# Prompt attention of a hybrid decoder step: two attention stages in one, paired compressed products, embedding products in an earlier stage

## The chip, the cores and the metric

One core of one Trainium2 chip. The time is device microseconds from the start of the program to its end; three runs of the kernel before gave 4402.3 to 4407.4, median 4404.5 us. The engines are TensorE (PE; its weight loads stand as PEld), VectorE (DVE), ScalarE (ACT), GpSimd (POOL) and SyncE (SP), whose queue issues most transfers. Each runs its own instruction stream in order and waits for the others by semaphores.

## The reference

One step of a four-layer decoder: 512 prompt tokens, and eight sample rows with 2048 past tokens each. Layers 0 and 3 mix tokens by sparse attention, layer 1 by RWKV-7, layer 2 by a convolution; a feed-forward part follows each. All is in f32. Of the sparse attention only the prompt's part is touched:

```python
q = rmsnorm(h @ w_q)                       # 16 heads of 64; k, v in 4 groups
kc, vc = compress(rows, pe, w1, w2, gain)  # 31 compressed keys and values a group;
                                           # hid = part + sum(pe * w1), silu, @ w2
s = q . kc * scale                         # compressed branch, q without rotary
p_cmp = masked_softmax(s, cmp_end <= t)
o_cmp = p_cmp @ vc
# selection and window branch: rotary q and k, causal softmax over all 512 tokens
# (8 blocks of 64, 16 may be chosen, so all are; the window is 512)
o = g[0] * o_cmp + g[1] * o_sel + g[2] * o_win
```

## The kernel before

The program is a list of stages, each with its own block of engine programs and tiles; a barrier stands between two stages, so no engine enters a stage before all have left the one before. `nsa_stage` runs for layers 0 and 3. Its prompt part has these stages:

- `nsa_project` (not touched) leaves queries, keys, values and gates of all tokens in `proj`, four tiles of 128 tokens, and a fifth with the sample rows. It also loads w1, w2 and pe_emb.
- `nsa_heads` (L1845). VectorE ropes one tile after the other into two buffers `qr` (L1975 to L1978), so tile 2 waits until tile 0's queries have been turned (L1973). TensorE turns, per tile, 8 blocks of plain queries, 8 of roped ones and 8 of doubled keys (L1910); ScalarE copies each group of 8 out (L1928). GpSimd doubles the keys (L1955). Last come the sample rows: rope, gather by GpSimd into `qs`, which lies in the memory of `oT` (L1963), 16 small transposes (L1919), four copies. SP stores the rows to HBM meanwhile (L1878 to L1891).
- `nsa_compress_prompt` (L1989). SP reads those rows back in another order as `seg`, in eight transfers (L2016). TensorE multiplies w1 by the position embedding (L2023; 2 x 16 products of one column, accumulated), ScalarE copies the result to `bias` (L2057). Then TensorE turns `seg` (L2029), multiplies by w1 (L2038) and w2 (L2044); the rest is a chain of short steps up to `kcT` (L2076), which holds each compressed key twice, in lanes 0 to 63 and 64 to 127.
- `nsa_attend_compressed` (L2103). Per tile and head one product of 64 rows, in lanes 0 to 63 for an even head and 64 to 127 for an odd one (L2129), then on VectorE `below_max` (addition of the mask, maximum, subtraction, L2149 to L2153), on ScalarE the exponential (L2137), on VectorE `weights` (L2162 to L2167: mask, sum, reciprocal, gate). The result is `pc`.
- `nsa_attend_causal` (L2183). 32 units (t, g, br): tile, key group, branch; four heads each. The function `order` writes one order that TensorE, ScalarE and VectorE all follow: scores of a unit stand two units ahead of its jobs. For each head: score (TensorE, four banks `bs`, L2260), mask and maximum (VectorE, L2374, L2378), exponential (ScalarE, L2318). For each unit GpSimd scales the probabilities (L2343). A job is one block of 128 keys, or the compressed block (b = -1, first job of every other unit): four transposes into one of two banks `bt` (L2273), a copy by VectorE or ScalarE in turn (L2393, L2331), and two jobs later the product with the values into `bo` (L2291). VectorE collects finished groups into `oT` (L2365).

A product of f32 operands appears as two instructions in the trace, a transpose as one. The DVE chain of semaphores (`chain.link`) makes VectorE wait for its own last result.

Of the kernel before, what the change touches and what calls it, by code (L numbers as in the profile page):

```python
# [1844 lines left out]
def nsa_heads(core, j, proj, qnT, qrT, kT, qblk, oT, tables):  # L1845
# [5 lines left out]
    stored = core.sig("nsh_stored")  # L1851
    cos, sin, _gq, _gk = tables
    NTT = NT + 1
    with ExitStack() as inner:
# [134 lines left out]
def nsa_compress_prompt(core, j, w1, w2, pe_emb, bias, g0, kcT, vc):  # L1989
# [3 lines left out]
    names = ("b", "b_done", "tr", "tr_done", "h", "h_done", "o", "v_done", "sq", "ss", "rt", "kn", "t", "t_done")  # L1993
    sg = {n: core.sig("ncp_" + n) for n in names}
    in_ = core.sig("ncp_in")
    with ExitStack() as inner:
# [23 lines left out]
        def _(pe):  # L2020
            for s in range(2):
                for i in range(CMP_LP):
                    mm = pe.matmul(bank[:, 4, s:s + 1], w1[:, s, i, :], pe_emb[:, s, i:i + 1],  # L2023
                                   start=(i == 0), stop=(i == CMP_LP - 1))
            mm.then_inc(sg["b"].sem, 1)
# [77 lines left out]
def nsa_attend_compressed(core, proj, qnT, kcT, pc):  # L2103

    nc, io = core.nc, core.io
    names = ("s", "smax", "exp")
    sg = {n: core.sig("nac_" + n) for n in names}
    in_ = core.sig("nac_in")
    with ExitStack() as inner:
        sb, ps = tiles(core, inner)  # L2110
        madd, mone = sb("madd", [P, NT, NC_P]), sb("mone", [P, NT, NC_P])
        mx, den = [sb(f"mx{u}", [P, 2, HP]) for u in range(2)], [sb(f"den{u}", [P, 2, HP]) for u in range(2)]
        bank = ps("bank", [P, 8, 512])
        block = inner.enter_context(nc.Block())

        def at(n, c):
            return sg[n].sem, sg[n].at(c)

        @block.sync
        def _(sync):  # L2120
            sync.dma_start(madd[:], io["c_cmp_add"]).then_inc(in_.sem, 16)
            sync.dma_start(mone[:], io["c_cmp_one"]).then_inc(in_.sem, 16)

        @block.tensor
        def _(pe):
            for t in range(NT):
                for h in range(NH):
                    d = slice(64 * (h % 2), 64 * (h % 2) + 64)
                    mm = pe.matmul(bank[:, 2 * t + h % 2, (h // 2) * 32:(h // 2) * 32 + NC_P],  # L2129
                                   qnT[d, h // 2, P * t:P * t + P], kcT[d, h // HG, :], start=True, stop=True)  # L2130
                mm.then_inc(sg["s"].sem, 1)

        @block.scalar
        def _(act):
            for t in range(NT):
                act.wait_ge(*at("smax", t + 1))
                act.activation(pc[:, t], pc[:, t], ACT.Exp).then_inc(sg["exp"].sem, 1)  # L2137

        @block.vector
        def _(dve):  # L2140
            chain = Chain(core, dve, "dve_chain")
            dve.wait_ge(in_.sem, in_.at(32))

            def below_max(t):
                Sf = pc[:, t].rearrange("p e h c -> p (e h) c")
                mxf = mx[t % 2][:].rearrange("p e h -> p (e h)")
                dve.wait_ge(*at("s", t + 1))
                for e in range(2):
                    ins = dve.tensor_tensor(pc[:, t, e], bank[:, 2 * t + e, 0:256].rearrange("p (h c) -> p h c", c=32)  # L2149
                                            [:, :, 0:NC_P], madd[:, t:t + 1, :].broadcast_to([P, HP, NC_P]), ALU.add)  # L2150
                    chain.link(ins)
# [19 lines left out]
            for t in range(NT):  # L2171
                if t + 1 < NT:
                    below_max(t + 1)
                weights(t)
            chain.close()

    in_.close(32)
    for n in names:
        sg[n].close(NT)
# [1053 lines left out]
```

## Time and profile before

| | |
|---|---|
| median of three runs | 4404.5 us |
| the profiled execution, its span | 4396.4 us |
| TensorE busy | 3804.6 us, 87% |
| VectorE busy | 1645.6 us, 37% |
| ScalarE busy | 1207.5 us, 27% |
| GpSimd busy | 885.3 us, 20% |

The page gives for the profiled execution its span, from the first instruction to the last; the time of a run holds what lies around it as well. A busy share is an average over many stages, and what a change in one of them does is read from that stage's stretch. The granted clock of TensorE is given as a share of 2.4 GHz; 0.50 is its lower level, 1.2 GHz, and a number between the two is a mean over time at either.

The prompt's stages of layer 0 lie at 159 to 424 us of the span, those of layer 3 at 3266 to 3528.

### The profile page before, as it was taken

How to read it: one execution, taken by the hardware profiler on the slowest of the kernel's cores; microseconds unless marked ns; L12 is line 12 of the kernel's file. 1: busy time of each engine (PE TensorE's matmuls, PEld its weight loads, DVE VectorE, ACT ScalarE, POOL GpSimd, SP SyncE). 2: the span in 40 equal slices, each digit the busy share in tenths (PEclk: the TensorE clock that was granted, in tenths of full speed). 3: DMA queues.
4: the chain of work that ended last, by engine and by line, in shares of the span. 5: the costliest groups of instructions: out<-in, count | busy, mean ns of one | idle time of the engine just before them, and what ended most of it. 6: DMA issues, size and time to landing. Idle time of an engine off the chain costs nothing. (4 is left out here: it accounts for less than half of the span.)

```text
span 4396.4 us, 83683 instructions
## 1 busy us (share of the span) xinstructions
PE 3804.6 (87%) x34068; PEld 3371.7 (77%) x34068; DVE 1645.6 (37%) x2510; ACT 1207.5 (27%) x1997; POOL 885.3 (20%) x720
## 2 busy tenths in 40 slices
PE   8788997699979936987999887999888979849999
PEld 7753785599978726877999856999876468639999
DVE  3586002233330275434332584332366700113332
ACT  3354112133210211222331243331234511113321
POOL 0334000033210012213331001332031410003330
PEclk9779998799989957988999998999987989969999
DMA  4201554422322110011222301223330056452222
GB/s 148 111 3 40 193 191 161 152 86 91 99 74 72 53 42 25 3 55 60 91 94 92 83 31 53 91 91 97 111 138 5 1 188 195 157 178 82 91 97 85
DMA packets 177115, 407.89 MB, mean 93 GB/s; under 512 B 38674, under 2 KB 95092, under 8 KB 175724
## 3 DMA queue, kind: packets, MB, share of 16 engines
q1 hardware_dynamic: 158388, 375.65, 25.7%
q10 hardware_dynamic: 13824, 16.78, 1.2%
q0 software_dynamic: 4672, 12.18, 0.8%
q8 instruction: 170, 2.79, 0.3%
q14 instruction: 61, 0.50, 0.0%
HBM read 387.89 MB, written 33.39 MB: 96 GB/s over the span
## 5 line engine op out<-in xcount | busy, mean ns | idle before, releaser
L252 PE MATMUL acc<-h_hi,ffn_w_lo 128*128 128x260 f32 x2816 | 800.1, 284 | 23.0 <-DVE ffn_w_lo L236 23.0
L252 PE MATMUL acc<-h_lo,ffn_w_hi 128*128 128x260 f32 x2816 | 802.9, 285 | 0.0
L252 PE MATMUL acc<-h_hi,ffn_w_hi 128*128 128x260 f32 x2816 | 799.1, 284 | 0.0
L231 ACT ACTIVATE ffn_w_hi<-ffn_w_raw 128x1024 fp32r<-128x1024 f32 (+1 forms) x240 | 275.1, 1146 | 1032.1 <-PE acc L252 1032.1
L252 PEld LDWEIGHTS acc<-h_hi,ffn_w_lo 128*128 128x128 f32 x2816 | 536.4, 190 | 25.6 <-DVE ffn_w_lo L236 25.6
L252 PEld LDWEIGHTS acc<-h_hi,ffn_w_hi 128*128 128x128 f32 x2816 | 535.3, 190 | 0.0
L252 PEld LDWEIGHTS acc<-h_lo,ffn_w_hi 128*128 128x128 f32 x2816 | 533.5, 189 | 0.0
L2536 PE MATMUL bh<-pages,cmp_w 128*128 128x256 f32 x2048 | 459.1, 384 | 47.8 <-DMA pages<-in_cache_kT 47.8
L236 DVE TENSOR_TENSOR ffn_w_lo<-ffn_w_raw,ffn_w_hi 128x1024 fp32r<-128x1024 f32 (+1 forms) x240 | 347.7, 1449 | 408.1 <-ACT ffn_w_hi L231 408.1
L2536 PEld LDWEIGHTS bh<-pages,cmp_w 128*128 128x128 f32 x2048 | 388.3, 192 | 110.5 <-DMA pages<-in_cache_kT 48.7
L252 PE MATMUL acc<-gu_lo,ffn_w_hi 128*128 128x260 f32 x1408 | 399.3, 284 | 0.0
L252 PE MATMUL acc<-gu_hi,ffn_w_hi 128*128 128x260 f32 x1408 | 398.3, 283 | 0.0
L252 PE MATMUL acc<-gu_hi,ffn_w_lo 128*128 128x260 f32 x1408 | 397.7, 282 | 0.0
L252 PEld LDWEIGHTS acc<-gu_hi,ffn_w_lo 128*128 128x128 f32 x1408 | 265.5, 189 | 0.0
L252 PEld LDWEIGHTS acc<-gu_hi,ffn_w_hi 128*128 128x128 f32 x1408 | 265.2, 188 | 0.0
L252 PEld LDWEIGHTS acc<-gu_lo,ffn_w_hi 128*128 128x128 f32 x1408 | 264.9, 188 | 0.0
L408 POOL TENSOR_TENSOR silu<-silu,std 128x520 f32<-128x520 f32 x88 | 141.4, 1607 | 429.0 <-ACT silu L341 429.0
L2609 DVE TENSOR_REDUCE ss<-sq 127x4 f32<-127x256 f32 x16 | 6.7, 420 | 545.9 <-ACT sq L2560 545.9
L461 PE MATMUL acc<-mixed,w 128*128 128x260 f32 x768 | 170.5, 386 | 20.2 <-DVE mixed L882 20.2
L413 POOL TENSOR_TENSOR gu_lo<-full,gu_hi 128x520 f32 x88 | 184.2, 2093 | 15.9 <-POOL gu_hi L411 15.9
L2343 POOL TENSOR_TENSOR pr<-pr,coef 128x512 f32<-128x512 f32 (+3 forms) x64 | 148.5, 2320 | 180.5 <-DVE coef L2359 180.5
L461 PEld LDWEIGHTS acc<-mixed,w 128*128 128x128 f32 x768 | 147.6, 192 | 43.5 <-issue 20.9
(481 smaller groups left out, 6807.5 us busy)
## 6 DMA issues: line engine op xcount, KB each, us to landing
pages<-in_cache_kT SPq DMA_DIRECT2D x240, 384.0 KB, 3.8
ffn_w_raw<-in_w_gu SPq DMA_DIRECT2D x176, 512.0 KB, 3.4
ffn_w_raw<-in_w_down SPq DMA_DIRECT2D x64, 704.0 KB, 4.0
out_win_sample<-in_cache_win SPq DMA_DIRECT2D x2, 8176.0 KB
w<-in_rwkv_rkv SPq DMA_DIRECT2D x24, 512.0 KB, 3.2
conv_w_raw<-in_conv_w SPq DMA_DIRECT2D x24, 512.0 KB, 3.4
oT<-in_nsa_w_in SPq DMA_DIRECT2D x8, 1304.0 KB, 6.3
nsa_w_raw<-in_nsa_w_in SPq DMA_DIRECT2D x8, 1304.0 KB
```

The costliest lines, as they stand in the source:

```text
L231: act.activation(self.hi[u][:, 0:kn, 0:width], self.raw[u][:, 0:kn, 0:width], ACT.Copy).then_inc(self.hi_ready.sem, 1)
L236: eng.tensor_tensor(self.lo[u][:, 0:kn, 0:width], self.raw[u][:, 0:kn, 0:width], self.hi[u][:, 0:kn, 0:width].bitcast(F32), ALU.subtract). ...
L252: mm = pe.matmul(out[:, a, 0:HALF], w[u][:, k, :], h[:, k0 + k, cols], start=(first and k == 0 and i == 0), stop=(last and k == kn - 1 and ...
L408: pool.tensor_tensor(silu[u][:, :], silu[u][:, :], std[:, :], ALU.mult).then_inc(silu_scaled.sem, 1)
L413: pool.tensor_tensor(lo, full[u][:, :], hi.bitcast(F32), ALU.subtract).then_inc(gu_done.sem, 1)
L461: mm = pe.matmul(acc[u][:, a, 0:HALF], slots[u][:, k, :], src[:, k, a * HALF:(a + 1) * HALF], start=(k == 0), stop=(k == K - 1))
L2343: pool.tensor_tensor(x, x, coef[u % 2][:, :].rearrange("p (h o) -> p h o", o=1) .broadcast_to([P, HG, P * (t + 1)]), ALU.mult).then_inc(sg ...
L2536: mm = pe.matmul(o[:, :, 1 - r:1 - r + NSEG_S].rearrange("p g (pg n) -> p g pg n", n=8), w1[:, s, i, :], x[:, s, 2 * gp:2 * gp + 2, lp], s ...
L2609: dve.tensor_reduce(ss[:], sq[:], AXX, ALU.add).then_inc(sg["ss"].sem, 1)
```

## The change

- The embedding products and the copy to `bias` move from `nsa_compress_prompt` to the beginning of TensorE's and ScalarE's programs in `nsa_heads`. They use bank 7, so the fourth group of transposes (n = 3) waits until the copy is done.
- `qs` gets a tile of its own. `qnT` now lies in the memory of `oT`.
- `kcT` gets a second half per group and is cleared by GpSimd: columns 0 to 30 hold the keys in lanes 0 to 63 and zeros below, columns 31 to 61 the other way round. ScalarE writes it in two copies. One product of all 128 rows then gives the scores of two heads.
- `nsa_attend_compressed` and `nsa_attend_causal` become `nsa_attend_prompt`. All compressed products stand first in TensorE's program, the mask's additions of all tiles first in VectorE's, with tile 0's maximum and subtraction. Tile 0's weights follow before head 4 of the order. For a later tile, maximum and subtraction stand six units ahead of its first unit, the exponential five, the weights three.

The places, cut to what counts:

```diff
-def nsa_heads(core, j, proj, qnT, qrT, kT, qblk, oT, tables):
+def nsa_heads(core, j, proj, qnT, qrT, kT, qblk, tables, w1, pe_emb, bias):
...
-        qs = oT[0:NB].rearrange("b k t -> b (k t)")[:, 0:2048].rearrange("b (i a n e d) -> b i a n e d", i=2, a=2, n=HG, e=2)
+        qs = sb("qs", [NB, 2 * D])[:].rearrange("b (i a n e d) -> b i a n e d", i=2, a=2, n=HG, e=2)
...
         @block.tensor
         def _(pe):
+            for s in range(2):
+                for i in range(CMP_LP):
+                    mm = pe.matmul(bank[:, 7, s:s + 1], w1[:, s, i, :], pe_emb[:, s, i:i + 1],
+                                   start=(i == 0), stop=(i == CMP_LP - 1))
+            mm.then_inc(bias_ready.sem, 1)
...
+                    if n == 3:
+                        pe.wait_ge(bias_done.sem, bias_done.at(1))
...
         @block.scalar
         def _(act):
+            act.wait_ge(bias_ready.sem, bias_ready.at(1))
+            act.activation(bias[:, :], bank[:, 7, 0:2], ACT.Copy).then_inc(bias_done.sem, 1)
...
+            act.wait_ge(*at("zero", 1))
             act.wait_ge(*at("t", 1))
-            act.activation(kcT[:].rearrange("p g n -> p (g n)"), bank[:, 0, 0:NG * NC_P], ACT.Copy
-                           ).then_inc(sg["t_done"].sem, 1)
+            for e in range(2):
+                d = slice(64 * e, 64 * e + 64)
+                act.activation(kcT[d, :, e, :], bank[d, 0, 0:NG * NC_P].rearrange("p (g n) -> p g n", g=NG), ACT.Copy
+                               ).then_inc(sg["t_done"].sem, 1)
+
+        @block.gpsimd
+        def _(pool):
+            pool.memset(kcT[:], 0.0).then_inc(sg["zero"].sem, 1)
...
+def nsa_attend_prompt(core, proj, qnT, kcT, qrT, kT, pc, vc, oT):
...
         @block.tensor
         def _(pe):
+            for t in range(NT):
+                for c in range(HP):
+                    mm = pe.matmul(compressed_bank(t)[:, 2 * NC_P * c:2 * NC_P * (c + 1)], qnT[:, c, P * t:P * t + P],
+                                   kcT[:, 2 * c // HG].rearrange("p e n -> p (e n)"), start=True, stop=True)
+                mm.then_inc(sg["cs"].sem, 1)
...
+                else:
+                    pe.wait_ge(*at("c_added", 2))
+                if b < 0:
+                    pe.wait_ge(*at("c_done", t + 1))
...
         @block.scalar
         def _(act):
+            def compressed_exp(t):
+                act.wait_ge(*at("c_below", t + 1))
+                act.activation(pc[:, t], pc[:, t], ACT.Exp).then_inc(sg["c_exp"].sem, 1)
+
+            compressed_exp(0)
             for i, n in order():
+                for t in range(1, NT):
+                    if n == first_job[first_unit(t) - 5]:
+                        compressed_exp(t)
...
         @block.vector
         def _(dve):
             chain = Chain(core, dve, "dve_chain")
-            dve.wait_ge(in_.sem, in_.at(16))
+            dve.wait_ge(in_.sem, in_.at(48))
...
+            for t in range(NT):
+                dve.wait_ge(*at("cs", t + 1))
+                dve.tensor_tensor(pc[:, t], compressed_bank(t)[:, 0:NH * NC_P].rearrange("p (c e n) -> p e c n", e=2, n=NC_P),
+                                  madd[:, t:t + 1, :].rearrange("p (a b) n -> p a b n", a=1).broadcast_to([P, 2, HP, NC_P]),
+                                  ALU.add).then_inc(sg["c_added"].sem, 1)
+                if t == 0:
+                    compressed_below(0)
             dve.wait_ge(*at("zero", 4))
...
             for i, n in order():
+                if i == 4:
+                    compressed_weights(0)
+                for t in range(1, NT):
+                    if n == first_job[first_unit(t) - 6]:
+                        compressed_below(t)
+                    if n == first_job[first_unit(t) - 3]:
+                        compressed_weights(t)
...
+            kcT = sbp("kcT", [P, NG, 2, NC_P])
+
+            qnT = oT[:]
+            nsa_heads(core, j, proj, qnT, qrT, kT, qblk, tables, w1, pe_emb, bias)
+            nsa_compress_prompt(core, j, w1, w2, bias, g0, kcT, vc)
+            nsa_attend_prompt(core, proj, qnT, kcT, qrT, kT, pc, vc, oT)
```

`compressed_below` and `compressed_weights` hold the passes of `below_max` and `weights`, but for the addition.

## Rows read from the trace of the kernel before

**Rows 1.** The page: busy time, share, instructions of TensorE; the chain that ended last.

```profile
PE 3804.6 (87%) x34068; PEld 3371.7 (77%) x34068; DVE 1645.6 (37%) x2510; ACT 1207.5 (27%) x1997; POOL 885.3 (20%) x720
...
PE 9%; DVE 0%; ACT 0%; issue 0%
```

**Rows 2.** Windows: stretch, length, PE PEld DVE ACT POOL busy (instructions), clock, DMA, GB/s.

```profile
159.10:164.50 5.40, 0.00 (x0) 0.00 (x0) 5.22 (x5) 0.00 (x0) 4.19 (x4) 0.50 0.76 269
...
185.10:199.00 13.90, 13.84 (x65) 13.86 (x66) 0.00 (x0) 0.01 (x1) 0.00 (x0) 0.50 0.33 76
...
206.60:216.80 10.20, 9.74 (x65) 9.56 (x65) 0.00 (x0) 2.01 (x3) 0.00 (x0) 0.76 0.00 0
...
222.80:248.20 25.40, 13.87 (x128) 13.76 (x128) 18.98 (x40) 3.75 (x5) 0.00 (x0) 0.50 0.03 6
248.20:251.00 2.80, 1.22 (x8) 0.96 (x8) 0.04 (x1) 0.00 (x0) 1.62 (x4) 0.50 0.12 32
251.00:280.00 29.00, 27.31 (x150) 17.04 (x150) 24.93 (x96) 18.74 (x77) 8.32 (x8) 0.74 0.00 1
280.00:312.00 32.00, 31.40 (x205) 15.57 (x204) 29.10 (x93) 21.58 (x72) 14.33 (x8) 1.00 0.00 1
312.00:352.00 40.00, 39.47 (x246) 18.74 (x248) 32.90 (x87) 24.13 (x68) 19.10 (x8) 1.00 0.00 1
```

**Rows 3.** Timeline, TensorE and ScalarE: start, us, what [idle before <- releaser].

```profile
164.51 1.97 PE L1910 MATMUL bank<-ident,proj 128*128 128x128 f32 x8 [13.90 <-DVE qr L1978]
...
185.16 13.79 PE L2023 MATMUL bank<-pe_emb,cmp_w 128*128 128x1 f32 x64 [0.81 <-PEq L1854]
198.88 7.03 PE L2029 MATMUL bank<-ident,seg 32*128 32x32 f32 x64
...
222.25 0.27 ACT L2076 ACTIVATE kcT<-bank 128x124 f32<-128x124 f32 x1 [2.09 <-PE bank L2049]
...
222.84 13.87 PE L2129 MATMUL bank<-kcT,qnT 64*128 64x31 f32 x128 [0.62 <-PEq L1996]
...
3329.36 13.86 PE L2129 MATMUL bank<-kcT,qnT 64*128 64x31 f32 x128 [0.62 <-PEq L1996]
```

**Rows 4.** Timeline, VectorE: passes of the compressed branch, and the first causal mask.

```profile
230.81 0.67 DVE L2152 TENSOR_REDUCE mx<-hT 128x16 f32<-128x496 f32 x1
...
232.11 0.67 DVE L2162 TENSOR_TENSOR hT<-hT,mone 128x496 f32<-128x496 f32 x1
...
234.94 0.87 DVE L2149 TENSOR_TENSOR hT<-bank,madd 128x248 f32<-128x248 f32 x2
...
250.96 0.30 DVE L2374 TENSOR_TENSOR bs<-bs,diag 128x128 f32<-128x128 f32 x1 [3.15 <-DMA diag<-in_c_causal]
...
3356.59 0.30 DVE L2374 TENSOR_TENSOR bs<-bs,diag 128x128 f32<-128x128 f32 x1 [2.26 <-DMA diag<-in_c_causal]
```

**Rows 5.** Timeline, VectorE in heads: rope of tile 0 and of tile 2.

```profile
159.21 1.14 DVE L1975 TENSOR_TENSOR tmp<-proj,sin 128x512 f32<-128x512 f32 x1 [5.10 <-PEq L1629]
...
168.29 0.69 DVE L1975 TENSOR_TENSOR tmp<-proj,sin 128x512 f32<-128x512 f32 x1
```

**Rows 6.** SP's timeline, last loads of seg; loads: count, size, us to landing.

```profile
189.59 1.30 SPq L2016 DMA_DIRECT2D seg<-out_rows_prompt  x2
...
seg<-out_rows_prompt SPq DMA_DIRECT2D x8, 128.0 KB, 2.6
...
diag<-in_c_causal SPq DMA_DIRECT2D x1, 64.0 KB, 2.7
```

**Rows 7.** Timeline, TensorE in the sample's compression.

```profile
622.45 1.88 PE L2501 MATMUL bo<-cmp_w,hid 128*127 128x64 f32 x16
624.16 7.12 PE L2536 MATMUL bh<-pages,cmp_w 128*128 128x256 f32 x32
```

**Rows 8.** Waits, 251 to 395 us: who waited for whom: us, times, longest.

```profile
DVE bs L2374 <- PE bs L2260: 19.1, 27, 2.8
PEld bs L2260 <- ACT pr L2318: 14.8, 30, 2.9
```

More of the change, by code:

```diff
@@ L1985, in nsa_heads, with nsa_compress_prompt @@
     stored.close(16 * (5 * NTT + 6))
+    bias_ready.close(1)
+    bias_done.close(1)
     core.end_stage()
-def nsa_compress_prompt(core, j, w1, w2, pe_emb, bias, g0, kcT, vc):
+def nsa_compress_prompt(core, j, w1, w2, bias, g0, kcT, vc):
     nc, io = core.nc, core.io
-    names = ("b", "b_done", "tr", "tr_done", "h", "h_done", "o", "v_done", "sq", "ss", "rt", "kn", "t", "t_done")
+    names = ("zero", "tr", "tr_done", "h", "h_done", "o", "v_done", "sq", "ss", "rt", "kn", "t", "t_done")
     sg = {n: core.sig("ncp_" + n) for n in names}
@@ L2020, in _ @@
         def _(pe):
[L2021 to L2025, printed above, removed]
             pe.wait_ge(in_.sem, in_.at(16 * 2 * NG))
@@ L2092, in _ @@
             chain.close()
-    for n, c in {"tr": 4, "tr_done": 4, "h": 2, "h_done": 2}.items():
-        sg[n].close(c)
     for n in names:
-        if n not in ("tr", "tr_done", "h", "h_done"):
-            sg[n].close(1)
+        sg[n].close({"tr": 4, "tr_done": 4, "h": 2, "h_done": 2, "t_done": 2}.get(n, 1))
     in_.close(16 * 2 * NG)
     core.end_stage()
-def nsa_attend_compressed(core, proj, qnT, kcT, pc):
+def nsa_attend_prompt(core, proj, qnT, kcT, qrT, kT, pc, vc, oT):
     nc, io = core.nc, core.io
[L2106 to L2151, printed above, removed]
-                chain.link(dve.tensor_reduce(mxf, Sf, AXX, ALU.max))
-                dve.tensor_tensor(Sf, Sf, mxf.rearrange("p (h o) -> p h o", o=1).broadcast_to([P, NH, NC_P]), ALU.subtract
-                                  ).then_inc(sg["smax"].sem, 1)
-            def weights(t):
-                Sf = pc[:, t].rearrange("p e h c -> p (e h) c")
-                denf = den[t % 2][:].rearrange("p e h -> p (e h)")
-                gate = proj[:, t, GATE_COL:PROJ].rearrange("p (h e j) -> p e h j", e=2, j=3)[:, :, :, 0]
-                dve.wait_ge(*at("exp", t + 1))
-                chain.link(dve.tensor_tensor(Sf, Sf, mone[:, t:t + 1, :].broadcast_to([P, NH, NC_P]), ALU.mult))
-                chain.link(dve.tensor_reduce(denf, Sf, AXX, ALU.add))
-                chain.link(dve.tensor_scalar(denf, denf, 0.5, None, ALU.max))
-                chain.link(dve.reciprocal(denf, denf))
-                chain.link(dve.tensor_tensor(den[t % 2][:], den[t % 2][:], gate, ALU.mult))
-                chain.link(dve.tensor_tensor(Sf, Sf, denf.rearrange("p (h o) -> p h o", o=1).broadcast_to([P, NH, NC_P]),
-                                             ALU.mult))
-            below_max(0)
[L2171 to L2179, printed above, removed]
-    core.end_stage()
@@ L2282, in values @@
                         pe.wait_ge(*at("zero", 4))
+                        pe.wait_ge(*at("c_added", NT))
                     if u >= 4:
@@ L2964, in nsa_stage @@
                 "p (t e c n) -> p t e c n", t=NT, e=2, c=HP)
-            with ExitStack() as early:
-                sbe, _ps = tiles(core, early)
-                qnT, kcT = sbe("qnT", [P, HP, SEQ]), sbe("kcT", [P, NG, NC_P])
-                nsa_heads(core, j, proj, qnT, qrT, kT, qblk, oT, tables)
-                nsa_compress_prompt(core, j, w1, w2, pe_emb, bias, g0, kcT, vc)
-                nsa_attend_compressed(core, proj, qnT, kcT, pc)
-            nsa_attend_causal(core, proj, qrT, kT, pc, vc, oT)
+            kcT = sbp("kcT", [P, NG, 2, NC_P])
[3 more added lines that the diff above has]
+            nsa_attend_prompt(core, proj, qnT, kcT, qrT, kT, pc, vc, oT)
         Sc, vcs = sb("Sc", [NC_S, P]), sb("vcs", [NC_S, NB, KVW])
```

40 lines of the change are left out of this document (32 added, 8 removed).

## The prediction

> **What bounds the kernel now.** I read the page first: TensorE is busy 87% of the span, and the chain that ended last reaches back only over the closing feed-forward stage [rows 1], so it says nothing about the prompt attention, which occurs twice (layers 0 and 3). I therefore cut the first occurrence into its stages with the windows view [rows 2] and read each engine's timeline inside them. Each stage ends in a barrier, so the stages add up, and what ends last differs:
>
> - heads (159.2 to 185.1): VectorE, with the rope of four token tiles and of the sample rows. It stops only for the buffers of tile 0, and TensorE waits for it;
> - compress (185.1 to 222.8): TensorE, first with 13.79 us of embedding products at the half clock (0.50, that is 1.2 GHz), then transposes, products and a short serial tail [rows 2, 3];
> - compressed branch (222.8 to 248.2): a VectorE chain of four steps; TensorE is through after 13.87 us [rows 3];
> - causal branch (from 248.2): VectorE's first mask waits for a DMA until 250.96 [rows 4]. After that VectorE is the fullest engine while t=0 is worked (24.93 of 29.0 us, TensorE's clock still low for about half of it); from t=1 on TensorE is (31.40 of 32.0 us, then 39.47 of 40.0), with VectorE at 91% and 82% [rows 2].
>
> The changed stages run twice. I work out the first occurrence, use it for both, and say where the second differs.
>
> **Embedding products moved into the heads stage.** These are 2 x 16 products, 64 instructions in the trace, at 215 ns each: 13.79 us [rows 3]. TensorE stood idle in heads until 164.51, when tile 0 was roped [rows 3], and its clock stood at 0.50 meanwhile; the products themselves ran at 0.50 from first to last where they are now, as the first work of a stage too [rows 2]. So I charge them the same 13.79 us: 159.2 to 173.0. All transposes queue behind them on TensorE, and ScalarE's copies and VectorE's buffers wait for those. VectorE's rope of tile 2 reuses tile 0's buffer and waits for tile 0's first sixteen; it started 3.8 us after them (168.29 after 164.51 [rows 3, 5]), so now at 176.8, **8.5 us late**. From there to the end (rope of tiles 2 and 3 and of the sample rows, then GpSimd's gather, two small groups of transposes, four copies) it is a serial chain with no idle time to give back, so heads ends 8.5 us later. The bias copy (about 0.2 us on ScalarE) and the wait for it before tile 1's transposes lie well ahead of need: nothing. The wait at the head of ScalarE's queue holds up the copies of tile 0, which can't start earlier anyway. Bounds: if the products ran at twice the clock, 6.9 us, they would end at 166.1 and VectorE would lose nothing; 8.5 is the other end, and the nearest row is the products' own.
>
> What does this give back in compress? The stage opens with eight loads of 128 KB. The last two occupy the queue from 189.59 to 190.89, so the last is issued at about 190.24 and lands 2.6 us later, at 192.9 [rows 6]. The embedding products hid that. Without them the transposes start at 192.9, not at 198.88 [rows 3]: 6.0 us won, not 13.8. **The move costs 8.5 - 6.0 = 2.5 us.** The tail now has two copies of 64 lanes in place of one of 0.27 us [rows 3]: 0.2 us. The clearing of kcT on GpSimd is done long before.
>
> A rule weighed here: the Trainium skill, "TensorE: Matmul & The Clock Gate", Part 1, says that the engine's throttled state is the default and that sustained matmul activity releases it. By that alone 13.8 us of back-to-back products would be mostly at the full clock. The trace differs: 0.50 throughout [rows 2]. By the rule the move would win about 6 us instead of costing 2.5.
>
> **Two heads per compressed product.** 64 products become 32, so 128 instructions become 64, but each has weights of 128 rows in place of 64. The old ones take 13.87/128 = 108 ns. The nearest row for the new form (128 rows, 127 columns of weights, 64 moving) is the sample's L2501: 16 instructions from 622.45 until the next group at 624.16, 107 ns at the full clock [rows 7], so 214 ns at half; the embedding products with the same weights say 215. 64 x 215 = 13.8 us: **TensorE wins nothing**, 0.1 us. Half the rows cost half the time before, and that is given up. Bounds: 6.9 us (clock 1.0) to 13.8. I take 13.8, because both the old products and the embedding products with the same weights left the clock at 0.50 for all of theirs [rows 2].
>
> **One stage for both branches.** Now measured from the start of the compressed stage. Before, the first causal mask comes 28.2 us later (250.96 [rows 4]; in the second occurrence 3356.59, 27.2 us after its products at 3329.36 [rows 3, 4], its DMA landing earlier). After, the three small loads are issued within the first 0.9 us and the last lands 2.7 us after its issue, as the mask's did [rows 6], which is when the first group of products ends (3.5 us); the clearing on GpSimd (1.6 us busy [rows 2]) is hidden too. All compressed products are queued on TensorE ahead of the first causal score, so the fourth group is ready at 13.8 + 0.3 and its addition (496 columns, about 0.7 us, as the other passes of that size [rows 4]) ends at 14.8. The first mask stands there: **12.9 us earlier** (mean of 13.4 and 12.4). One barrier, one DMA wait and most of the four-step VectorE chain leave the path.
>
> They don't leave VectorE. Per token tile the maximum and the subtraction take 1.30 us (230.81 to 232.11), the weights 2.83 us (232.11 to 234.94) [rows 4]. Tile 0's weights stand between head 3 and head 4 with VectorE busy on both sides: +2.8. TensorE and ScalarE get up to three heads ahead meanwhile, which shortens the gaps of the cold start: -1.0, estimated. The other three tiles put 3 x 4.13 = 12.4 us into the loop, at units 2 and 5, 10 and 13, 18 and 21 of 32. What of it shows? Ends: 0 (VectorE idles 4.07, 2.90 and 7.10 us in these three stretches [rows 2]) and 12.4. My values: in t=0 the short pass falls into the half-clock part, where VectorE waits for TensorE, 0.5; the long one into the part where VectorE is full, 2.8. In t=1 and t=2 TensorE sets the pace and four score banks let VectorE lag about a head or two (a unit of four heads takes 4.0 and 5.0 us): the short passes free, the long ones about half, 1.7 and 1.0. Sum 6.0. GpSimd scales probabilities at the same time, and VectorE passes with both inputs in SBUF were stretched by a working GpSimd in heads (the same pass 1.14 us beside 0.69 [rows 5]): +0.5.
>
> Here the Trainium skill bears on the cost: "SBUF — State Buffer", section "Who interferes with whom", says that a VectorE instruction with two SBUF inputs contends with a GpSimd instruction that reads SBUF, and the other waits. The rows of rope agree; the causal loop before has only VectorE work with an operand in PSUM, so no row shows how much it costs there.
>
> **Sum per occurrence:** 8.5 - 6.0 + 0.2 - 0.1 - 12.9 + 2.8 - 1.0 + 6.0 + 0.5 = -2.0 us; twice -4.0. The trace's span is 4396.4 and the median of the runs 8.1 above it; I take the difference as unchanged. Forecast: 4404.5 - 4.0 = **4400.5**.
>
> **Rivals.**
>
> 1. *The inserted VectorE steps cost in full (slower).* Place: t=0 to t=2 of the loop. For it: VectorE is at 86 to 91% in the first two stretches, every head passes it twice in order, and TensorE waits for ScalarE's exponential 30 times, VectorE for TensorE 27 times, in the loop [rows 8]: little slack either way. Against: 14.1 us of idle VectorE in the three stretches. Price: 12.4 in place of 6.0, +6.4 per occurrence, 4413; with the three two-input passes per tile stretched by 0.45/0.69, about +3.4 more, 4420. With these steps above 8.5 us in the loop (6.5 in my sum) the change is no gain, above 12.9 it is a measurable loss.
> 2. *The clock rises during the compressed products*, since each now has all 128 rows, as the hidden-layer products of compress have. For it: in their stretch the mean is 0.76 over 10.2 us, so they were at half for about 5 us [rows 2]. Then 5 + 8.8/2 = 9.4 us in place of 13.8, and the loop opens warm, which saves perhaps 2 us of its gaps: -6.4 each, 4388. Against: the half clock under the two kinds of product nearest in shape. The page on the clock gate named above is on this rival's side.
> 3. *The inserted steps are hidden* in the idle VectorE time: -6.5 each, 4387.5. Against: in t=0 the idle time is mostly ahead of unit 5.
> 4. *The embedding products are hidden in heads* at a full clock: -8.5 each, 4383.5. Against: the 0.50 in every stretch that bears on it [rows 2].
>
> **How the numbers follow.** Forecast 0.46 (own range 4394 to 4407), rival 1 0.23, rival 2 0.12, rival 3 0.12, rival 4 0.07. About 0.2%, 8.8 us, is what a measurement of this kernel can tell from no change. Rivals 2 to 4 lie beyond it on the fast side (0.31), with 0.08 of the forecast: 0.39. Rival 1 lies beyond 4413.3 with about half: 0.12. The rest, 0.49, is no change. The range 4387 to 4414 leaves out rival 4 and the far half of rival 1.
>
> **What would show it.** In the changed trace: the embedding products at 0.50 and 13.8 us from the start of heads, rope of tile 2 about 8.5 us later; seg's transposes 7.8 us after compress starts; 64 compressed instructions at about 215 ns; the first mask 14.8 us after that stage's start; t=0 about 3 us longer, t=1 and t=2 1 to 2 each. The prediction falls if the granted clock in the first two is 1.0, or if the loop grows by under 3 or over 12 us.

## The result: slower, by 0.65%

The changed kernel takes 4434.3 us (median; 4429.5 to 4436.5) beside 4403.8 for the kernel before (4402.3 to 4407.4): ratio 1.0065, 95% interval 1.0051 to 1.008. The forecast was 4400.5 with a range of 4387 to 4414, so the prediction is wrong, and in the direction of its rival 1. The profiled execution took 4429.5 us, with a span of 4427.6.

### The profile page after: what moved, and what is told of

Its sections match the earlier page's. It is cut to its first block and busy times, and to the rows that moved or that the text cites. A ratio compares the mean times of both kernels' runs of the same rounds, so it can differ in the third digit from the quotient of the medians.

```text
span 4427.6 us, 83429 instructions
## 1 busy us (share of the span) xinstructions
PE 3823.5 (86%) x33940; PEld 3376.2 (76%) x33940; DVE 1655.0 (37%) x2502; ACT 1207.9 (27%) x1999; POOL 888.1 (20%) x722
## 5 line engine op out<-in xcount | busy, mean ns | idle before, releaser
L2533 PE MATMUL bh<-pages,cmp_w 128*128 128x256 f32 x2048 | 461.2, 384 | 46.8 <-DMA pages<-in_cache_kT 46.8
L413 POOL TENSOR_TENSOR gu_lo<-full,gu_hi 128x520 f32 x88 | 185.4, 2106 | 14.7 <-POOL gu_hi L411 14.7
L2277 ACT ACTIVATE pr<-bs,nm 128x128 f32<-128x128 f32 (+3 forms) x256 | 134.8, 527 | 178.0 <-DVE nm L2375 168.2
```

The lines of the kernel that those rows point to most:

```text
L413: pool.tensor_tensor(lo, full[u][:, :], hi.bitcast(F32), ALU.subtract).then_inc(gu_done.sem, 1)
L2277: act.activation(pr[u % NPR][:, hh, 0:P * (t + 1)], bs[:, i % NS, 0:P * (t + 1)], ACT.Exp, bias=nm[:, i % NS:i % NS + 1], accum_out=den[u ...
L2533: mm = pe.matmul(o[:, :, 1 - r:1 - r + NSEG_S].rearrange("p g (pg n) -> p g pg n", n=8), w1[:, s, i, :], x[:, s, 2 * gp:2 * gp + 2, lp], s ...
```

## The profile after

The page, as [rows 1]: busy TensorE, and the chain that ended last.

```profile
PE 3823.5 (86%) x33940; PEld 3376.2 (76%) x33940; DVE 1655.0 (37%) x2502; ACT 1207.9 (27%) x1999; POOL 888.1 (20%) x722
...
PE 9%; DVE 0%; ACT 0%; issue 0%
```

TensorE has 128 instructions fewer and is busy 19 us *longer*: it ran more of its work at the half clock. Where, the stages of the first occurrence show, beside [rows 2] (same columns: stretch, length, busy time and instructions of TensorE, its weight loads, VectorE, ScalarE, GpSimd; granted clock; DMA share and GB/s).

```profile
159.70:173.40 13.70, 13.66 (x65) 13.69 (x65) 8.87 (x8) 0.00 (x0) 4.19 (x4) 0.50 0.69 238
194.60:203.60 9.00, 0.00 (x0) 0.00 (x0) 0.00 (x0) 0.00 (x0) 0.29 (x1) 0.50 0.68 117
...
227.90:241.70 13.80, 13.80 (x64) 13.70 (x64) 3.37 (x5) 1.86 (x2) 1.58 (x4) 0.50 0.06 15
...
242.62:278.95 36.33, 30.74 (x159) 18.30 (x158) 33.26 (x117) 20.19 (x81) 8.31 (x8) 0.73 0.00 1
278.95:324.06 45.11, 41.88 (x224) 19.30 (x223) 36.75 (x103) 23.99 (x76) 15.51 (x8) 0.83 0.01 1
324.06:378.41 54.35, 47.83 (x282) 21.64 (x283) 45.49 (x107) 28.60 (x79) 22.34 (x9) 0.97 0.01 1
378.41:439.12 60.71, 58.09 (x360) 27.18 (x359) 39.58 (x90) 31.05 (x74) 28.79 (x8) 1.00 0.00 1
```

The last four lines are the loop, from the start of the first mask to the start of the last copy of the output, cut where GpSimd's 9th, 17th and 25th scaling pass starts; these are the quarters t=0 to t=3 below. Cut the same way, the kernel before had 30.9, 34.2, 46.7 and 60.7 us with clocks 0.75, 1.00, 1.00, 1.00; its t=1 and t=2:

```profile
281.87:316.08 34.21, 33.61 (x221) 16.55 (x218) 30.75 (x95) 23.10 (x75) 15.14 (x9) 1.00 0.01 1
316.08:362.74 46.66, 46.09 (x282) 21.27 (x282) 38.17 (x99) 28.09 (x78) 21.98 (x8) 1.00 0.00 1
```

The quarter without insertions (t=3) is the same to 0.01 us. The other three have grown by 5.4, 10.9 and 7.7 us; in the second occurrence by 6.6, 7.1 and 7.7.

TensorE's timeline of the first three stages, as [rows 3], and VectorE's, as [rows 4, 5]:

```profile
159.74 13.78 PE L1898 MATMUL bank<-pe_emb,cmp_w 128*128 128x1 f32 x64 [8.57 <-PEq L1629]
...
203.62 7.03 PE L2036 MATMUL bank<-ident,seg 32*128 32x32 f32 x64 [9.79 <-DMA seg<-out_rows_prompt]
...
227.90 7.06 PE L2196 MATMUL bt<-kcT,oT 128*128 128x62 f32 x32 [0.97 <-PEq L2008]
234.75 7.04 PE L2196 MATMUL bo<-kcT,oT 128*128 128x62 f32 x32
```

```profile
177.15 0.69 DVE L1985 TENSOR_TENSOR tmp<-proj,sin 128x512 f32<-128x512 f32 x1 [8.44 <-PE bank L1918]
...
242.62 0.30 DVE L2371 TENSOR_TENSOR bs<-bs,diag 128x128 f32<-128x128 f32 x1
```

All of this is as forecast, to within 0.4 us, but one item: seg's transposes start 9.0 us after the stage's start (194.60), not 7.8. The rope of tile 2 is 8.9 us late, the 32 paired products, 64 instructions, take 13.8 us at 0.50, and the first mask stands 14.7 us after its stage's first product, in the second occurrence too. The loss is in the loop behind it, and two things can be read there. VectorE and GpSimd around the insertion for t=3, each engine's timeline:

```profile
339.82 0.66 DVE L2315 TENSOR_REDUCE mx<-hT 128x16 f32<-128x496 f32 x1
340.52 2.74 DVE L2316 TENSOR_TENSOR hT<-hT,mx 128x496 f32<-128x496 f32 x1
...
361.64 1.90 DVE L2327 TENSOR_SCALAR cden<-cden 128x16 f32<-128x16 f32 x1
```

```profile
339.99 2.75 POOL L2302 TENSOR_TENSOR pr<-pr,coef 128x1536 f32<-128x1536 f32 x1 [2.45 <-DVE coef L2349]
...
360.39 3.11 POOL L2302 TENSOR_TENSOR pr<-pr,coef 128x1536 f32<-128x1536 f32 x1 [3.59 <-DVE coef L2349]
```

**Hold-up.** The subtraction takes 0.68 us elsewhere; here it ends at 343.26, 0.5 us after GpSimd's scaling (342.74). The tensor_scalar on 16 columns takes 0.17 elsewhere, here 1.90, and ends with GpSimd's pass too. Over the first occurrence: 0.35 + 1.21 + 2.06 on the subtractions and 0.87 + 1.73 on the tensor_scalars, 6.2 us. It isn't chance: the insertion stands right behind the coefficients that release that scaling pass. The Trainium skill ("SBUF — State Buffer", "Who interferes with whom") says that the engine that issues first keeps the shared ports for its whole instruction, that tensor_scalar can be hit too and tensor_reduce is not; by that rule the trace agrees (L2315 takes 0.66 beside the same GpSimd pass).

**Clock.** After the insertion for t=1 (269.99 to 272.78 on VectorE), TensorE's timeline, and windows of 4 us, columns as above:

```profile
273.44 0.66 PE L2223 MATMUL bt<-ident,pr 128*128 128x128 f32 x4 [1.18 <-DVE prT L2390]
```

```profile
270.00:274.00 4.00, 2.82 (x20) 1.36 (x18) 3.79 (x11) 0.49 (x3) 0.12 (x1) 1.00 0.00 0
274.00:278.00 4.00, 3.39 (x13) 1.39 (x12) 3.83 (x13) 2.68 (x10) 1.04 (x1) 0.94 0.00 0
278.00:282.00 4.00, 4.00 (x16) 1.93 (x16) 2.75 (x11) 2.71 (x9) 1.89 (x1) 0.50 0.01 2
282.00:286.00 4.00, 4.00 (x21) 1.80 (x20) 3.10 (x10) 1.66 (x6) 1.89 (x1) 0.70 0.01 4
```

TensorE stands idle for 1.2 us, waiting for VectorE's copy behind the inserted block, and then again in two waits of 0.4 and 0.3 us; the granted clock, 1.00 before, goes to 0.50 behind them, and TensorE, now always busy (4.00 of 4.00 us), sets the pace at half speed. The second occurrence has the same passes and the same hold-up, but a higher clock in t=1, and takes 41.3 us there and not 45.1:

```profile
3402.70:3444.01 41.31, 37.55 (x221) 17.91 (x218) 36.19 (x103) 23.73 (x76) 15.52 (x9) 0.92 0.01 1
```

## The experiments

In all tables and verdicts the loop runs from the first mask to the last output copy, and "first mask" is counted from the stage's first compressed product; first and second occurrence are divided by a stroke. Each ratio is to runs of the kernel before made together with that kernel's (medians 4403.1 to 4403.8 us). The lengths come from one profiled execution of each kernel. Those of t=1 and t=2 repeat to 0.1 us between kernels that agree in the loop, those of t=0 differ by up to 1.6 us between the two occurrences, the changed kernel's t=1 by 3.8, and whole times of one kernel spread by several us; so small verdicts go by the lengths.

| kernel | us | ratio to before (95%) | first mask | loop | t=0 | t=1 | t=2 |
|---|---|---|---|---|---|---|---|
| before | 4403.8 | 1 | 28.1/27.2 | 172.5/171.3 | 30.9/29.7 | 34.2/34.2 | 46.7/46.7 |
| changed | 4434.3 | 1.0065 (1.0051–1.008) | 14.7/14.7 | 196.5/192.7 | 36.3/36.3 | 45.1/41.3 | 54.4/54.3 |
| e1_bias_back | 4421.0 | 1.0045 (1.0032–1.0058) | 14.7/14.7 | 196.4/192.9 | 36.3/35.7 | 45.1/42.2 | 54.3/54.4 |
| e2_upfront | 4401.8 | 1.0002 (0.9993–1.001) | 24.0/24.0 | 172.5/172.5 | 30.9/30.9 | 34.2/34.2 | 46.7/46.7 |
| e3_shifted | 4414.8 | 1.0032 (1.002–1.0043) | 14.7/14.7 | 189.6/189.6 | 37.4/37.4 | 40.4/40.4 | 51.0/51.0 |
| e4_spread | 4406.9 | 1.0012 (1.0003–1.002) | 14.7/14.7 | 183.2/181.7 | 38.3/36.8 | 36.7/36.7 | 47.5/47.5 |
| e5_warm | 4418.7 | 1.0036 (1.0022–1.005) | 14.7/14.7 | 189.6/190.4 | 35.7/37.3 | 39.9/39.0 | 53.4/53.4 |
| e10_both | 4414.1 | 1.0028 (1.0018–1.0038) | 14.7/14.7 | 186.6/186.6 | 36.6/37.4 | 38.8/38.0 | 50.5/50.5 |
| e6_split | 4385.6 | 0.9959 (0.9946–0.9972) | 24.0/24.0 | 172.3/171.5 | 30.7/29.9 | 34.2/34.2 | 46.7/46.7 |
| e7_pool | 4378.4 | 0.9942 (0.9929–0.9956) | 15.5/15.5 | 177.3/175.7 | 35.6/34.1 | 34.2/34.2 | 46.8/46.7 |
| e8_pool_all | 4378.2 | 0.9946 (0.9932–0.996) | 20.5/20.5 | 171.5/171.7 | 29.8/30.1 | 34.2/34.2 | 46.8/46.7 |
| e9_warm_start | 4381.6 | 0.9958 (0.9944–0.9972) | 20.5/20.5 | 172.3/171.7 | 30.7/30.1 | 34.2/34.2 | 46.8/46.7 |

**The embedding products, back in compress** (e1_bias_back).

```diff
 nsa_heads, tensor:
-            for s in range(2):
-                for i in range(CMP_LP):
-                    mm = pe.matmul(bank[:, 7, s:s + 1], w1[:, s, i, :], pe_emb[:, s, i:i + 1],
-                                   start=(i == 0), stop=(i == CMP_LP - 1))
 nsa_compress_prompt, tensor, ahead of seg's wait:
+            for s in range(2):
+                for i in range(CMP_LP):
+                    mm = pe.matmul(bank[:, 4, s:s + 1], w1[:, s, i, :], pe_emb[:, s, i:i + 1],
+                                   start=(i == 0), stop=(i == CMP_LP - 1))
```

> The changed kernel with one part undone: the 64 embedding instructions are again the first work of compress. My theory of this part: in heads they cost 8.9 us per occurrence (from the traces: heads 25.96 before, 34.90 after, less 0.05) and give back 4.7 in compress (13.75 until the seg transposes before, 9.02 after), so undoing it saves 4.2 twice: 4434.3 - 8.4 = 4426, and heads lasts 26.0 again, compress 38 again. Rival: heads' new tile for the gathered rows and the embedding products' clock have a part in the slower loop; then the loop too gets shorter and the time falls below 4420.

Heads' transposes start at 164.6 again and seg's 13.7 us after the start of the embedding products, as before (199.04 after 185.32); the loop is unchanged. From the start of heads to the first compressed product it takes 64.0 us in both occurrences, the changed kernel 68.2 and 67.7. So the move costs 4.2 and 3.7 us and has no hand in the loop. The time fell by 13.3 rather than 8.4; by the two ratios it is 0.0020 of 4403, 8.8.

**No insertion in the loop** (e2_upfront; the exponentials of tiles 1 to 3, three of 0.6 us on ScalarE, leave the loop as well).

```diff
-                if t == 0:
-                    compressed_below(0)
+                compressed_below(t)
+                if t:
+                    compressed_weights(t - 1)
+            compressed_weights(NT - 1)
...
-                    if n == first_job[first_unit(t) - 6]:
-                        compressed_below(t)
-                    if n == first_job[first_unit(t) - 3]:
-                        compressed_weights(t)
```

> The changed kernel, but all four tiles' maximum, subtraction, exponential and weights are done ahead of the first mask, in the order of before; none stands in the loop. Theory A (the passes put into the loop made it longer: 24.0 us in the first occurrence, 21.4 in the second, from the first mask to the next stage): the loop is 173 to 175 us again as before, the first mask comes at 24 us after the stage's start in place of 14.8, net -14.7 and -12: about 4407. Rival B (the loop is slower for another reason: the new places of tiles, the scores' shared banks, a colder start): the loop loses only the 2.7 us of weights(0), and with the later mask the time rises to about 4447.

Windows of t=1 and t=2:

```profile
282.28:316.50 34.22, 33.62 (x221) 16.54 (x218) 30.75 (x95) 23.16 (x75) 15.15 (x9) 1.00 0.01 1
316.50:363.16 46.66, 46.09 (x282) 21.24 (x282) 38.17 (x99) 28.12 (x78) 21.98 (x8) 1.00 0.01 1
```

The loop is back at 172.5 us and the clock at 1.00. All of the loop's growth comes from the insertions; shared banks, the tiles' new places and the opening of the loop cost nothing beyond the 1.2 us by which t=0 is longer than before in the second occurrence. What remains of the change is a draw.

**The same blocks, off GpSimd's pass** (e3_shifted).

```diff
-                    if n == first_job[first_unit(t) - 6]:
+                    if i == 4 * (first_unit(t) - 5 + 2):
                         compressed_below(t)
-                    if n == first_job[first_unit(t) - 3]:
+                    if i == 4 * (first_unit(t) - 2 + 2):
                         compressed_weights(t)
```

> The changed kernel; the maximum with subtraction and the weights of tiles 1 to 3 stand one place later in the order: not behind the coefficients that release GpSimd's scaling pass, but ahead of the first mask of the next unit, when that pass is over. Same passes, same number, still in blocks of 1.3 and 2.7 us. Theory A1 (a good part of the loop's growth is VectorE passes held up while GpSimd's scaling pass runs: 0.35 + 1.21 + 2.06 on the subtractions and 0.87 + 1.73 on the small tensor_scalar in the first occurrence, 6.2 us): these passes take 0.68 and 0.17 everywhere, and the time falls by 2 x 6 or more: 4422 or less. Rival A2 (the blocks' own 4.1 us and the fall of TensorE's clock after each are the cause, the hold-up is hidden): within 4 us of 4434.

VectorE's timeline at two of the blocks, and the windows of t=1 and t=2:

```profile
295.14 0.68 DVE L2316 TENSOR_TENSOR hT<-hT,mx 128x496 f32<-128x496 f32 x1
...
309.29 0.17 DVE L2327 TENSOR_SCALAR cden<-cden 128x16 f32<-128x16 f32 x1
```

```profile
278.73:319.15 40.42, 37.64 (x224) 18.19 (x224) 34.45 (x103) 23.65 (x76) 15.16 (x9) 0.91 0.01 1
319.15:370.19 51.04, 47.71 (x281) 21.57 (x281) 41.66 (x107) 28.42 (x79) 21.99 (x9) 0.97 0.00 1
```

The hold-up is gone (0.68, 0.17; VectorE's busy time in t=2 falls from 45.5 to 41.7) and the loop is 6.9 and 3.1 us shorter, 5.0 on average: A1 holds by the time, 4414.8, though the clock still falls (0.91, 0.97). The 5.0 us are not all hold-up: in the first occurrence the clock of t=1 rose too, from 0.83 to 0.91. In the second, where it is alike (0.92 and 0.91 in t=1, 0.97 in t=2), the loop is 3.1 us shorter; that is nearer to what the hold-up costs by itself, half of the 6.2 us that it adds to VectorE's passes.

**Cut into single passes** (e4_spread; the exponentials stand one unit earlier too).

```diff
+                    at_head = {(-7, 2): (compressed_below, 0), (-6, 0): (compressed_below, 1),
+                               (-5, 0): (compressed_weights, 0), (-5, 2): (compressed_weights, 1),
+                               (-4, 0): (compressed_weights, 2), (-3, 0): (compressed_weights, 3)}
+                    for (back, hh), (step, part) in at_head.items():
+                        if i == 4 * (first_unit(t) + back + 2) + hh:
+                            step(t, part)
```

> The changed kernel; the same passes for tiles 1 to 3, but each by itself at a head's step (none over 0.7 us), the two-input ones ahead of a unit's first mask when GpSimd is not scaling, two to seven units earlier than the tile needs them. Theory A2 (blocks of VectorE work leave TensorE idle, its granted clock falls to half afterwards, and that is the larger part of the 24 us): granted clock 1.00 through t=1 and t=2, loop growth only weights(0) with 2.7 and VectorE's missing time, 1 to 5 us: 4396 to 4404. Rival A3 (VectorE's time counts in full however it is cut): growth 2.7 + 12.4 = 15 in place of 24 and 21, 4434 - 15 = 4419; if contention alone matters, as for the shifted blocks, 4422.

Windows of t=0 to t=2:

```profile
241.28:279.61 38.33, 33.81 (x164) 19.79 (x162) 33.09 (x117) 20.72 (x81) 8.31 (x9) 0.69 0.00 1
279.61:316.30 36.69, 34.19 (x221) 16.84 (x218) 34.11 (x103) 23.55 (x76) 15.14 (x9) 1.00 0.01 2
316.30:363.79 47.49, 46.16 (x282) 21.26 (x282) 41.58 (x107) 28.60 (x79) 21.97 (x9) 1.00 0.00 1
```

With the same passes TensorE keeps 1.00 in t=1 and t=2, which grow by 2.5 and 0.8 us where the changed kernel's grew by 9.0 (mean of the two occurrences) and 7.7. Theory A2 fails in t=0: it grows by 7.3 us (2.7 of it the weights of tile 0), with VectorE busy for 33.09 of 38.33 us there, so the total lands at 4406.9, above the 4396 to 4404 expected. Cutting helped in t=1 and t=2, where TensorE was at 1.00, and not in t=0 at 0.69. The passes also stand earlier here; what that did and what the cutting did was not measured apart.

**TensorE kept busy over the idle places** (e5_warm; repeated products write the same bank with the same values).

```diff
+REPEATS = {35: 3, 53: 4, 65: 3, 83: 3, 95: 7}
...
+                for _again in range(REPEATS.get(i, 0)):
+                    pe.matmul(bs[:, i % NS, 0:P * (t + 1)], qrT[d, c, P * t:P * t + P],
+                              kT[d, br * NG + g, 0:P * (t + 1)], start=True, stop=True)
```

> The changed kernel with its blocks of VectorE work in their places; only five score products are repeated (3, 4, 3, 3 and 7 times more, into the same bank with the same result), those after which TensorE stood idle for 1.2, 1.6, 1.6, 1.4 and 3.9 us behind the blocks. TensorE now has work in most of that idle time, and the added products fit into it. Theory C (a part of the loop's growth is the clock: the granted clock falls to half after each idle time, and TensorE was busy 41.9 and 37.6 us in t=1 where 33.6 would do, 47.8 in t=2 where 46.1 would do): clock 1.00 through t=1 and t=2, 4 to 9 us less per occurrence: 4416 to 4426. Rival (VectorE's blocks and their hold-up set the time, TensorE at half clock only fills time in which it would wait): same time as the changed kernel, 4431 to 4438.

Windows of t=1 and t=2:

```profile
277.71:317.56 39.85, 39.11 (x236) 19.87 (x236) 36.45 (x103) 23.68 (x76) 15.51 (x8) 0.97 0.01 1
317.56:370.95 53.39, 52.63 (x302) 24.99 (x302) 45.57 (x107) 28.49 (x79) 22.34 (x8) 1.00 0.00 1
```

TensorE does *more* work, VectorE the same (36.5 and 45.6 us busy, hold-up included), and the loop is 6.9 and 2.3 us shorter, more where the changed kernel's clock was lower (t=1 at 0.83 and 0.92): the clock is a cause of its own, 4.6 us on average.

**Both taken away** (e10_both: e3_shifted with REPEATS = {35: 4, 67: 5, 87: 2, 99: 3}).

> The blocks of VectorE work moved off GpSimd's scaling pass as in e3_shifted, and the score products after which TensorE still stood idle there (1.6, 2.4, 0.9 and 1.8 us) repeated 4, 5, 2 and 3 times more as in e5_warm, so both causes are taken away at once. Measured so far, first mask to last output copy, mean of the two occurrences: before 171.9, changed 194.6, shifted 189.6 (-5.0), repeated 190.0 (-4.6). If hold-up and clock are two separate terms they add: about 185 us with the clock at 1.00 in t=1 and t=2, 4414.8 - 9 = 4406, and what is left above before, 13, is weights(0) with 2.7 and most of the other tiles' 12.4 us of VectorE work. If they are one thing seen twice: 188 to 190, 4412 to 4416.

The loop is 186.6 us, 8.0 below the changed kernel's mean of 194.6, where adding the two gives 9.6 and one thing seen twice 5. In the second occurrence, where shifting the blocks left the clock as it was, the two won 3.1 and 2.3 us and win 6.1 together; in the first, where the shift also raised the clock, 6.9 and 6.9, and 9.9 together. So by the lengths they are two causes, counted double where the shift raised the clock. The median, 4414.1, lies where the rival had it; it hardly differs from e3_shifted's, but its runs spread from 4406.6 to 4420.1, and the loops differ by 3.0. Windows of t=1 and t=2:

```profile
279.61:318.37 38.76, 38.41 (x231) 19.05 (x232) 34.40 (x103) 23.73 (x76) 15.14 (x9) 0.97 0.01 1
318.37:368.90 50.53, 49.96 (x292) 23.14 (x292) 41.80 (x107) 28.42 (x79) 21.97 (x9) 1.00 0.00 1
```

What is left above before is 14.7 us: nearly as much as the inserted passes themselves, 15.1, that is 2.7 (tile 0's weights) + 12.4. By quarters it is 6.7 in t=0, 4.2 in t=1 and 3.9 in t=2, beside 6.8, 4.1 and 4.1 of inserted passes.

**The embedding products divided** (e6_split: e2_upfront with `EMB_HEADS = 12` products in heads, 20 under compress's loads).

> As the kernel with all passes ahead of the loop (e2_upfront, 4401.8), and the embedding products divided: 12 of the 32 in heads ahead of the first transposes (12 x 0.43 = 5.2 us, from 159.7 to 164.9 where the first rope ends at about 165.0), 20 in compress (8.6 us) under the loads that land 9.0 us after that stage's start. Theory (each part is hidden, so heads loses nothing and compress keeps the 4.7 us): 8.7 us less per occurrence, 4401.8 - 17.4 = 4384. Rival (heads' first transposes or the loads come later with products beside them): 4390 to 4398.

TensorE's timeline:

```profile
159.24 5.25 PE L1900 MATMUL bank<-pe_emb,cmp_w 128*128 128x1 f32 x24 [8.62 <-PEq L1629]
164.54 1.97 PE L1920 MATMUL bank<-ident,proj 128*128 128x128 f32 x8
...
185.09 8.66 PE L2038 MATMUL bank<-pe_emb,cmp_w 128*128 128x1 f32 x40 [0.81 <-PEq L1858]
194.08 2.12 PE L2044 MATMUL bank<-ident,seg 32*128 32x32 f32 x18 [0.33 <-DMA seg<-out_rows_prompt]
```

Both parts are hidden: heads' transposes start where they did before (164.51 [rows 3]) and TensorE waits 0.33 us for seg. From the start of heads to the first compressed product it takes 58.4 and 59.6 us, e2_upfront with all products in heads 68.0 and 67.8, e1_bias_back with all in compress 64.0. The time is 16 us less than e2_upfront's: faster than before by 0.41%.

**GpSimd does the two multiplications of the weights** (e7_pool; e8_pool_all with every pass ahead of the first mask).

```diff
 gpsimd, ahead of the scaling passes:
+                pool.tensor_tensor(Sf, Sf, mone[:, t:t + 1, :].broadcast_to([P, NH, NC_P]), ALU.mult
+                                   ).then_inc(sg["c_one"].sem, 1)
...
+                pool.tensor_tensor(Sf, Sf, denf.rearrange("p (h o) -> p h o", o=1).broadcast_to([P, NH, NC_P]), ALU.mult
+                                   ).then_inc(sg["c_done"].sem, 1)
 vector, compressed_weights (the second, with denf, goes likewise):
-                chain.link(dve.tensor_tensor(Sf, Sf, mone[:, t:t + 1, :].broadcast_to([P, NH, NC_P]), ALU.mult))
 vector, e7_pool alone, in the loop:
+                if n == first_job[1]:
+                    compressed_weights(2)
+                if n == first_job[2]:
+                    compressed_below(3)
+                if n == first_job[4]:
+                    compressed_weights(3)
```

> As e6_split, but GpSimd, idle ahead of the loop, does the weights' two multiplications (about 0.92 us each by its rate in the scaling passes, 1.89 for 1024 columns); tiles 0 and 1 are finished ahead of the loop in VectorE's waits for the groups of products; of tiles 2 and 3, maximum, subtraction and sums stand as three blocks of 1.3 us in t=0, where one such block cost nothing in the changed kernel. Theory: first mask at 15 to 16 us after the stage's start in place of 24.0, loop 172.5 plus 0 to 3.9: 5 to 9 us less per occurrence, 4366 to 4374. Rival (the two engines block each other, each by the other's pass): first mask at 17 to 19 us and no gain beyond 2 us each, 4380 to 4384.

> As e7_pool, but all of tiles 2 and 3 too stands ahead of the first mask, none in the loop. VectorE has 3.3 us of work per group of products that comes every 3.45: first mask at 18 to 19 us after the stage's start, loop 172.5 as before: 5 to 6 us less per occurrence than e6_split, 4372 to 4374; later than e7_pool if blocks of 1.3 us are hidden in t=0, earlier if they are not.

From the first compressed product to the last output copy, first mask and loop together, e6_split takes 196.2 and 195.5 us, e7_pool 192.8 and 191.2, e8_pool_all 192.0 and 192.2: 3 to 4 us less, not the 5 to 9 of e7_pool's expectation nor the 5 to 6 of e8_pool_all's. e7_pool's first mask comes at 15.5 us, as expected, but its blocks in t=0 are not hidden: t=0 is 5.0 and 4.2 us longer than e6_split's, where three blocks of 1.3 us were put in. e8_pool_all's first mask comes at 20.5 us, not at 18 to 19. GpSimd's passes are slower than I reckoned in proportion from 1024 columns, 1.02 and 1.14 us for 496 columns (the nearer row was the scaling of 512 columns in t=0). e8_pool_all, GpSimd's timeline:

```profile
229.87 1.02 POOL L2320 TENSOR_TENSOR hT<-hT,cden 128x496 f32<-128x496 f32 x1
232.51 1.14 POOL L2313 TENSOR_TENSOR hT<-hT,mone 128x496 f32<-128x496 f32 x1 [1.62 <-ACT hT L2273]
...
242.80 1.04 POOL L2336 TENSOR_TENSOR pr<-pr,coef 128x512 f32<-128x512 f32 x1 [2.45 <-DVE coef L2393]
```

Both are faster than the kernel before, by 0.58% (0.44 to 0.71) and 0.54% (0.40 to 0.68), and can't be told from each other.

**A warm start of the loop** (e9_warm_start).

```diff
+            for _ in range(24):
+                pe.transpose(bs[:, NS - 1, 0:P], qnT[:, 0, 0:P], core.ident[:, :])
```

> As e8_pool_all, and 24 transposes whose result nobody reads stand on TensorE between the last group of compressed products and the first score, where it waits some 6 us for VectorE. Theory (the loop's first quarter runs with a mean granted clock of 0.79 only because TensorE comes into it at the half clock): clock near 1.00 from the first score, t=0 27 to 28 us in place of 30, 4 to 6 us less in all: 4373. Rival (VectorE, 26.7 us busy in that quarter, or the way of each head through the engines sets t=0): t=0 stays at 29.5 to 30, time within 2 us of 4378.

The theory failed. TensorE's timeline, and windows around the first mask (238.06):

```profile
231.24 4.88 PE L2214 MATMUL bs<-ident,oT 128*128 128x128 f32 x24
236.05 0.71 PE L2222 MATMUL bs<-kT,qrT 64*128 64x128 f32 x8
239.22 3.45 PE L2222 MATMUL bs<-kT,qrT 64*128 64x128 f32 x12 [2.45 <-ACT pr L2291]
```

```profile
234.00:238.00 4.00, 2.77 (x21) 2.41 (x19) 3.79 (x9) 0.62 (x1) 2.17 (x2) 0.81 0.00 0
238.00:242.00 4.00, 2.78 (x11) 2.62 (x11) 3.73 (x17) 2.75 (x12) 1.33 (x2) 0.62 0.01 2
242.00:246.00 4.00, 4.00 (x20) 2.77 (x20) 3.48 (x14) 2.58 (x12) 1.78 (x2) 0.50 0.00 0
```

The transposes did raise the clock (a mean of 0.81, where e8_pool_all had 0.50), but TensorE then waited 2.45 us for ScalarE's first exponential of the loop, the clock went back to 0.50, and t=0 stayed at 30.7 and 30.1. The time, 4381.6, can't be told from e8_pool_all's. Whether t=0 gets shorter when the clock is held through the first heads is open.

## Why the prediction was wrong

Terms per occurrence, by the prediction's own sum (stage lengths from the first occurrence, the loop as mean of the two):

- *Embedding products in heads, +8.5*: right, +8.9 (194.60 − 159.74 = 34.9 where it was 25.9).
- *Compress, −6.0*: too large. The loads landed 9.0 us after the stage's start, 1.2 later than worked out from the last issue and 2.6 us; compress is 33.3 us long instead of 37.7, with the tail −4.4. The move of the products did not hold the loads up: in e1_bias_back, where the products stand over the loads again, these too take 1.0 us longer from issue to landing than before (the first line before, the second e1_bias_back; first occurrence):

```profile
DMA to landing us min/median/max: 2.5/2.6/2.9
DMA to landing us min/median/max: 3.2/3.6/4.0
```

e6_split to e9_warm_start have medians of 3.6 to 3.8 as well. Which other part of the change does it is open.

- *Paired products, −0.1; first mask, −12.9*: right (13.8 us at 0.50; −13.4 and −12.5).
- *Weights of tile 0, +2.8*: the block took 2.7 (244.76 to 247.5). *Head start, −1.0, and t=0's +3.3*: not measured one by one; with the weights t=0 grew by 6.0, where the sum with GpSimd's part had at most 5.6.
- *In-loop steps of t=1 and t=2 and GpSimd, 1.7 + 1.0 + 0.5*: **the step that failed.** t=1 and t=2 grew by 9.0 and 7.7, 16.7 us. I argued that TensorE sets the pace there and VectorE may lag by a head or two, so the short passes are free and half of each long block is hidden. That took VectorE's idle share (9 and 18%) for slack. In t=1 and t=2 of the kernel before, that idle time was spread over short waits for scores, none longer than 0.9 us (281.87 to 362.74: us, times, longest):

```profile
DVE bs L2374 <- PE bs L2260: 9.1, 16, 0.9
```

Blocks of 1.3 and 2.7 us don't go into such waits: with hold-up and clock mostly taken away, VectorE's own time shows nearly in full (14.7 of 15.1 us, e10_both). Cut up and placed earlier, the same passes cost 3.3 us in t=1 and t=2 together, of 8.3 (e4_spread). On top come two terms that I had at +0.5 and at nothing: the hold-up behind GpSimd's pass, 3.1 us by itself where the clock was alike (e3_shifted), and the clock, 2.3 and 6.9 us (e5_warm); both together 8.0 on average. The prediction said that no row prices the hold-up, since the loop before has only VectorE work with an operand in PSUM. That reading is not quite right: `coef` (L2359, 128x4, 0.16 us) has two inputs in SBUF. But it stands ahead of the GpSimd pass that it releases, and the insertions stand behind it. A unit of four heads takes 4.3 and 5.8 us in t=1 and t=2 (34.2 and 46.7 divided by eight), not the 4.0 and 5.0 of the prediction.

The sum of what was measured is 8.9 − 4.4 − 12.9 + 22.7 = +14.3 per occurrence, 28.6 in all, beside 30.5 between the medians. Rival 1 named the place: it had VectorE's time in full and a stretch of 3.4 us by GpSimd, but nothing for the clock, and its 4420 is still 14 us short. Rivals 2 and 4 were rightly doubted: the compressed and the embedding products stayed at 0.50. Rival 3, the steps hidden, is refuted by the same loop. The prediction named a loop longer by over 12 us as a sign that it falls, and the loop grew by 22.7.

## What to carry to other kernels

In this loop, idle time of an engine was worth what its single gaps could hold: before laying a block of work into it, look at how long each wait is, and cut the block to that size or put it where the engine waits in one piece, as ahead of this loop. Ask also what runs beside the inserted pass (here the very pass that the instruction just ahead of it releases), and what a wait of TensorE, where it sets the pace, does to its granted clock. Work that only fills another engine's wait, as the embedding products did under the loads, loses its cover when it is moved; dividing it between two waits (12 and 20 products) beat either place: heads and compress together took 58.4 us, beside 64.0 with all in compress and 68.0 with all in heads.

## What was not expected of the hardware

- In the changed kernel TensorE's granted clock went from 1.00 to 0.50 after an idle time of 1.2 us and two waits of 0.4 and 0.3 us behind it; filling this and four other idle places with useless products kept t=1 and t=2 at 0.97 to 1.00 and made the kernel 0.3% faster (e5_warm beside the changed kernel).
- A VectorE pass of 16 columns, 0.17 us, took 1.90 beside a GpSimd pass, and ended with it (363.54 and 363.50): what counted was how long GpSimd's pass still had to run, not the size of VectorE's.
